# Turning V in three steps of a head, in pairs and behind the last product, in a two-layer attention and Fourier encoder

## The chip, the cores and the metric

One NeuronCore of a Trainium2 chip runs the whole program. The metric is device time in microseconds (us), from one execution of the compiled program; lower is better.

## The reference

The reference is an encoder trunk of two layers in float32, applied to a prompt of 2048 rows and a sample of 256 rows, each row 1024 wide, with the same weights. Layer 0 is differential attention with a distance penalty, layer 1 a grouped Fourier mixing. Only the attention is touched here:

```python
    proj = h @ w_in
    q, k, v, z = jnp.split(proj, 4, axis=-1)
    ...
        s = jnp.einsum('bhmqd,bhmkd->bhmqk', qb, k, preferred_element_type=f32) * scale
        ...
        s = s - (slopes[:, None, None] * dist)[None, :, None]
        p = jax.nn.softmax(s, axis=-1)
        pd = p[:, :, 0] - lam * p[:, :, 1]
        return jnp.einsum('bhqk,bhkv->bhqv', pd.astype(v.dtype), v)
```

There are 8 heads. Each has two score maps (m = 0 and 1), whose softmaxes are combined into one weight matrix `pd`, which multiplies V (128 wide).

## The kernel before

The program runs as six stages one after the other: a projection (`ia`), the attention (`attend`, tiles named `pa_...`), a projection back (`oa`), a gate projection (`fg`), the Fourier layer (`fl`), and a last projection (`of`). The change lies in `attend` alone, which in the trace runs from about 887 to 2168 us.

`attend` loops over 8 heads h and, in each, over 17 steps q = 0 to 16. A step 0 to 15 makes the scores of one block of 128 query rows against all 2048 keys. The scores of a block are four halves of 1024 columns, j = 0 to 3: halves 0 and 1 are map 0, halves 2 and 3 are map 1. Step 16 does the same for the short sample. Every engine has its own queue, written out by hand in the `step` functions, and works it off strictly in the order written:

- TensorE (PE in the profile), for each step: score halves 0 and 1 (L626, L630, with a diagonal part at L629), then `turn(0)`, `pair(0)`, `turn(1)`, half 2, `pair(1)`, `turn(2)`, half 3, `turn(3)`, `pair(2)`, `turn_value`, `pair(3)`. A `turn(c)` is four 128x128 transposes (L658) of the softmax weights of the block two steps earlier; a `pair` is two matmuls, four records (L689), of V against the turned weights of a pair of blocks. In step 1 only `turn(0)` is there; in step 3 the pairs shrink to one product for the sample (L678). `turn_value(c)` is four transposes of a 512-column chunk of V (L667), two for the last chunk, number 4. V has five chunks, 0 to 4.
- VectorE (DVE): the maximum of each half (L817), the negated maximum of each map once both its halves are in (L823), and the combination of the two maps of the block before (L855).
- ScalarE (ACT): the exponentials of the four halves (`exp(j)`, L761), which need the negated maximum of their map, and the copies that take turned blocks out of PSUM: `take(c)` (L741) for weights and `take_v(c)` (L747) for V. Its order in a step is `take(0)`, `take(1)`, `exp(0)`, `take(2)`, `exp(1)`, `take(3)`, `exp(2)`, `take_v`, `exp(3)`.
- GpSimd (POOL) scales map 1 (L894); SyncE (SP) issues the DMAs.

PSUM holds three score halves in a ring (`RING = 3`), one bank `turned` that all transposes go through, and one accumulator `o_acc`. So each turn, of weights or of V, waits until ScalarE has taken the turn before it (`turned_out`), and a score half waits for the exponential of the half three before it (`exps`). `order` lists the turns of a head in the order of TensorE's queue and `unit` numbers them; before, V's chunk t - 1 is turned in step t, for t = 1 to 5.

The turned V lies in one buffer, `vv`, which the products of the head before still read in its blocks 0 to 7 in step 1, 8 to 15 in step 2 and 16 to 17 in step 3. The products of the new head read blocks 0 to 7 in step 4 and 8 to 15 in step 5.

SyncE loads V of the next head in step 6, once the last chunk of this head's V has been turned.

Of the kernel before, what the change touches and what calls it, by code (L numbers as in the profile page):

```python
# [54 lines left out]
def hold(eng, held, sem, value):  # L55

    eng.wait_ge(sem, value)
    eng.sem_inc(held, 1)
# [334 lines left out]
def attend(nc, qk_hi, qk_lo, v_dram, o_dram, consts, lam_vectors, copies):  # L393
# [14 lines left out]
    with ExitStack() as stack:  # L408
# [61 lines left out]
        order = []  # L470
        for t in range(STEPS):
            order += [(t, "w", c) for c in range(1 if t == 1 else NC)]
            order += [(t, "v", t - 1)] if 1 <= t <= NC + 1 else []
        UNITS = len(order)
        place = {x: n for n, x in enumerate(order)}
        SKIPPED = NC + 1
# [1 line left out]
        def unit(h, t, kind, c):  # L478
            return UNITS * h + place[(t, kind, c)] - SKIPPED
# [43 lines left out]
        with nc.Block() as block:  # L523
            @block.sync
            def _(sp):
                def row(src, h, at, rows, t0, n):
                    return src[bass.ds(h, 1), at:at + rows, t0:t0 + n].rearrange("a p t -> p (a t)")

                def maps(src, h, t0, n):
                    return src[bass.ds(h, 1), :, t0:t0 + n].rearrange("a (n p) t -> p (a n) t", p=HD)  # L530

                def load_k(h, hs, n):
                    sp.dma_start(f32(ka[0:HD, hs, n]), row(qk_hi, HEADS + h, HD * n, HD, 0, S)).then_inc(k_in[hs][n], 16)
                    sp.dma_start(f32(ka[HD:P, hs, n]), row(qk_hi, HEADS + h, HD * n, HD, 0, S)).then_inc(k_in[hs][n], 16)
                    sp.dma_start(f32(kb[0:HD, hs, n]), row(qk_lo, HEADS + h, HD * n, HD, 0, S)).then_inc(k_in[hs][n], 16)

                def load_q(h, g):
                    s, t0 = g % 2, g * PAIR
                    sp.dma_start(f32(qa[0:HD, s]), maps(qk_hi, h, t0, PAIR)).then_inc(q_in[s], 16)
                    sp.dma_start(f32(qa[HD:P, s]), maps(qk_lo, h, t0, PAIR)).then_inc(q_in[s], 16)  # L540
                    sp.dma_start(f32(qb[0:HD, s]), maps(qk_hi, h, t0, PAIR)).then_inc(q_in[s], 16)
                    for n in range(2):
                        sp.dma_start(f32(qb[HD:, s, n]), row(consts["penalty"], h, 0, ALIBI, t0, PAIR)).then_inc(q_in[s], 16)
                    sp.dma_start(f32(diag[:, s]), row(consts["diag"], h, 0, P, 0, P)).then_inc(q_in[s], 16)

                def load_sample(h):
                    for dst, src, head in ((ka_s[0:HD], qk_hi, HEADS + h), (ka_s[HD:], qk_hi, HEADS + h),
                                           (kb_s[0:HD], qk_lo, HEADS + h), (qa_s[0:HD], qk_hi, h),
                                           (qa_s[HD:], qk_lo, h), (qb_s[0:HD], qk_hi, h)):
                        sp.dma_start(f32(dst), maps(src, head, T0, SHORT)).then_inc(sample_in, 16)  # L550
                    for n in range(2):
                        sp.dma_start(f32(qb_s[HD:, n]), row(consts["penalty"], h, 0, ALIBI, 0, SHORT)).then_inc(sample_in, 16)
                    sp.dma_start(f32(diag_s[:]), row(consts["diag"], h, 0, P, 0, P)).then_inc(sample_in, 16)

                def load_v(h):
                    sp.dma_start(vt[:], row(v_dram, h, 0, P, 0, T)).then_inc(v_in, 16)


                load_q(0, 0)
                load_k(0, 0, 0)  # L560
                sp.dma_start(f32(kb[HD:, 0, 0]), consts["position"]).then_inc(first_in, 16)
                sp.dma_start(f32(ident_r[:]), consts["ident"]).then_inc(first_in, 16)
                load_k(0, 0, 1)
                sp.dma_start(f32(kb[HD:, 0, 1]), consts["position"]).then_inc(first_in, 16)
                load_q(0, 1)
                lambda_load(sp, lam, lam_vectors)
                sp.dma_start(ident[:], consts["ident"]).then_inc(consts_in, 16)
                load_v(0)
                for n in range(2):
                    sp.dma_start(f32(kb[HD:, 1, n]), consts["position"]).then_inc(consts_in, 16)  # L570
                    sp.dma_start(f32(kb_s[HD:, n]), consts["position"][:, 0:SHORT]).then_inc(consts_in, 16)

                def step(h, hs, q):
                    parts = step_parts(h, q)
                    follows = not (isinstance(h, int) and h >= HEADS - 1)
                    if parts["score"] and q % 2 == 0 and q < NB and (q + 2 < NB or follows) and not (is_first(h) and q == 0):
                        hold(sp, sp_held, scores, SCORES * h + 4 * q)
                        nxt = q // 2 + 1
                        load_q(h, nxt) if nxt < NP else load_q(h + 1, 0)
                    if parts["out"]:  # L580
                        g, back = OUT_AT[q]
                        hold(sp, sp_held, o_copied, OUTS * (h - back) + g + 1)
                        if g < NP:
                            sp.dma_start(row(o_dram, h - back, 0, P, g * PAIR, PAIR), o_out[:, g % 2]).then_inc(o_stored[g % 2], 16)
                        else:
                            sp.dma_start(row(o_dram, h - back, 0, P, T0, SHORT), o_out_s[:]).then_inc(short_stored, 16)
                    if follows and q in (2, 3):

                        if not is_first(h):
                            hold(sp, sp_held, scores, SCORES * h)  # L590
                        load_k(h + 1, 1 - hs, q - 2)
                    if follows and q == 6:
                        hold(sp, sp_held, turns, unit(h, NC + 1, "v", NC) + 1)
                        load_v(h + 1)
                    if parts["score"] and q == 7:
                        if not is_first(h):
                            hold(sp, sp_held, scores, SCORES * h)
                        load_sample(h)
                    if is_first(h) and 8 <= q < 8 + len(copies):

                        hold(sp, sp_held, scores, SCORES * h + 4 * q)
                        sp.dma_start(copies[q - 8][0], copies[q - 8][1]).then_inc(copied, 16)
                run(sp, step)
                for s in range(2):
                    sp.wait_ge(o_stored[s], 16 * HEADS * NP // 2)
                sp.wait_ge(short_stored, 16 * HEADS)
                sp.wait_ge(copied, 16 * len(copies))

            @block.tensor
            def _(pe):  # L610
# [59 lines left out]
                def pair_product(h, q, quarter):  # L670
                    g, part, back = product_at(q)
                    if g == NP:

                        if quarter == 0:
                            pe.wait_ge(turned_out, unit(h, 1, "w", 0) + 1)
                            wait(pe, o_copied, OUTS * (h - back) + g)
                            for k in range(2):
                                mm = pe.matmul(o_acc[:], vv[:, NB + k], wt_s[:, k], start=k == 0, stop=k == 1)  # L678
                            mm.then_inc(pair_done, 1)
                        return  # L680
                    k0 = 8 * part + 2 * quarter
                    if k0 == 0:
                        pe.wait_ge(turned_out, unit(h, q - 1, "w", NC - 1) + 1)
                        wait(pe, o_copied, OUTS * (h - back) + g)
                    if k0 == 8 and q == 5:

                        pe.wait_ge(turned_out, unit(h, NC, "v", NC - 1) + 1)
                    for k in range(k0, k0 + 2):
                        mm = pe.matmul(o_acc[:], vv[:, k], wt[:, g % 2, k], start=k == 0, stop=k == NB - 1)  # L689
                    if k0 == NB - 2:  # L690
                        mm.then_inc(pair_done, 1)

                def step(h, hs, q):
# [18 lines left out]
                    def turn_value(c):  # L712
                        if parts["score"] and (q, "v", c) in place:
                            turn_v(h, q, c)
# [8 lines left out]
                    half(3)  # L723
                    turn(3)
                    pair(2)
                    turn_value(q - 1)
                    pair(3)
                run(pe, step)

            @block.scalar  # L730
            def _(act):
# [44 lines left out]
                def step(h, hs, q):  # L776
# [24 lines left out]
                    exp(1)  # L801
                    take(3)
                    exp(2)
                    if parts["score"] and (q, "v", q - 1) in place:
                        take_v(h, q, q - 1)
                    exp(3)
                run(act, step)

            @block.vector
# [1413 lines left out]
```

## Time and profile before

| | |
|---|---|
| time, median of 3 runs | 3218.3 us (3217.02 to 3220.71) |
| the profiled execution's own time | 3218.3 us |
| its span, first to last instruction | 3216.6 us, 1.7 us less than its time |
| mean granted TensorE clock | 0.954 of 2.4 GHz |
| busy share of the span: PE, DVE, ACT, POOL | 93%, 50%, 42%, 25% |
| transposes of V (L667) | 144, eighteen for each head |
| copies of turned V (L747) | 40, five for each head |

A matmul's end in the profile is modelled and overlaps with the start of the next one, so the length of one record is not what it costs: that is the distance from its start to the start of the next record on the engine.

### The profile page before, as it was taken

The page shows a single profiled execution, that of the slowest core. Times are in us where ns is not written, and L with a number is a line of the kernel's source. Part 1 is how long each engine was busy: PE and PEld are TensorE (multiplying, and loading weights), DVE is VectorE, ACT ScalarE, POOL GpSimd, SP SyncE. Part 2 cuts the span into 40 slices and gives each one's busy share as a digit, 9 for nine tenths or more (in the row PEclk, how much of TensorE's full clock was granted, in tenths as well). Part 3 has the DMA queues.
Part 4 walks back from the last instruction along what each step waited for, and adds up shares of the span by engine and source line. Part 5 has one row for each costly group of instructions (what it writes and reads, how often), then busy time and mean ns, then how long its engine had stood idle before and what let it go on. Part 6 is the DMA issues. An engine that isn't in the chain of part 4 may idle for free. (4 is left out here: it accounts for less than half of the span.)

```text
span 3216.6 us, 42276 instructions
## 1 busy us (share of the span) xinstructions
PE 2978.5 (93%) x15084; PEld 2491.1 (77%) x15084; DVE 1604.4 (50%) x1832; ACT 1338.7 (42%) x2294; POOL 788.4 (25%) x392
## 2 busy tenths in 40 slices
PE   6999999999689999999999999995997998996699
PEld 4888888888568787878787878873776998974587
DVE  8322221111078787778778887865873102431222
ACT  6111110011167777777777777763442322221221
POOL 1223322322012222222222222213331320220542
PEclk6999999999889999999999999997998997898799
DMA  5333332222344414141314131105553413453743
GB/s 175 121 114 117 116 112 67 68 74 67 89 120 158 102 38 101 34 101 34 101 35 101 34 100 35 48 22 177 180 187 133 162 67 105 118 163 125 251 171 107
DMA packets 226332, 340.27 MB, mean 106 GB/s; under 512 B 22315, under 2 KB 172139, under 8 KB 220668
## 3 DMA queue, kind: packets, MB, share of 16 engines
q1 hardware_dynamic: 221548, 321.23, 31.8%
q0 software_dynamic: 4608, 16.78, 2.0%
q8 instruction: 100, 1.64, 0.2%
q14 instruction: 76, 0.62, 0.1%
HBM read 224.68 MB, written 126.03 MB: 109 GB/s over the span
## 5 line engine op out<-in xcount | busy, mean ns | idle before, releaser
L817 DVE TENSOR_REDUCE pa_half_max<-pa_score 128x1 f32<-128x1024 f32 x512 | 625.3, 1222 | 234.0 <-PE pa_score L630 233.7
L761 ACT ACTIVATE pa_p<-pa_score,pa_neg_max 128x1024 f32<-128x1024 f32 x512 | 568.0, 1111 | 74.2 <-DVE pa_neg_max L823 70.7
L894 POOL TENSOR_SCALAR pa_p<-pa_p,pa_inv_sum,pa_lam_neg 128x2048 f32<-128x2048 f32 x128 | 262.5, 2051 | 1018.3 <-DVE pa_inv_sum L844 1018.3
L689 PE MATMUL pa_o_acc<-pa_wt,pa_vv 128*128 128x256 f32 x2048 | 510.3, 380 | 1.0 <-ACT pa_o_out_s L796 0.3
L626 PE MATMUL pa_score<-pa_ka,pa_qa 128*128 128x512 f32 x1024 | 455.7, 445 | 41.4 <-DMA pa_kb<-const_position 26.8
L118 PE MATMUL ia_acc<-ia_xh,ia_wh 128*128 128x512 f32 (+1 forms) x1280 | 471.2, 368 | 0.0
L119 PE MATMUL ia_acc<-ia_xl,ia_wh 128*128 128x512 f32 (+1 forms) x1280 | 471.2, 368 | 0.0
L120 PE MATMUL ia_acc<-ia_xh,ia_wl 128*128 128x512 f32 (+1 forms) x1280 | 470.8, 368 | 0.0
L630 PE MATMUL pa_score<-pa_kb,pa_qb 96*128 96x512 f32 x1024 | 423.6, 414 | 0.0
L741 ACT ACTIVATE pa_wt<-pa_turned 128x512 f32<-128x512 f32 x512 | 306.0, 598 | 259.8 <-PE pa_turned L658 258.8
L689 PEld LDWEIGHTS pa_o_acc<-pa_wt,pa_vv 128*128 128x128 f32 x2048 | 366.3, 190 | 44.5 <-ACT pa_o_out_s L796 2.1
L350 DVE TENSOR_TENSOR ia_stage<-ia_acc,ia_rstd 128x512 f32<-128x512 f32 (+1 forms) x160 | 102.1, 638 | 554.1 <-PE ia_acc L120 553.5
L658 PE MATMUL pa_turned<-pa_ident,pa_p 128*128 128x128 f32 x2048 | 315.5, 276 | 8.8 <-ACT pa_wt L741 8.0
L658 PEld LDWEIGHTS pa_turned<-pa_ident,pa_p 128*128 128x128 f32 x2048 | 239.3, 141 | 88.2 <-ACT pa_wt L741 47.6
L855 DVE SCALAR_TENSOR_TENSOR pa_p<-pa_p,pa_inv_sum 128x2048 f32<-128x2048 f32 x128 | 300.0, 2344 | 0.1
L321 ACT ACTIVATE ia_stage<-ia_stage 128x512 fp32r<-128x512 f32 (+3 forms) x120 | 70.7, 589 | 494.4 <-DVE ia_stage L350 494.4
L118 PEld LDWEIGHTS ia_acc<-ia_xh,ia_wh 128*128 128x128 f32 x1280 | 241.4, 189 | 40.4
L120 PEld LDWEIGHTS ia_acc<-ia_xh,ia_wl 128*128 128x128 f32 x1280 | 241.3, 188 | 40.2
L119 PEld LDWEIGHTS ia_acc<-ia_xl,ia_wh 128*128 128x128 f32 x1280 | 241.4, 189 | 39.9
L626 PEld LDWEIGHTS pa_score<-pa_ka,pa_qa 128*128 128x128 f32 x1024 | 196.5, 192 | 83.8 <-DMA pa_kb<-const_position 27.0
L630 PEld LDWEIGHTS pa_score<-pa_kb,pa_qb 96*128 96x128 f32 x1024 | 196.7, 192 | 34.0
L255 POOL TENSOR_TENSOR ia_wh<-ia_raw,ia_norm_w 128x1024 fp32r<-128x1024 f32 x32 | 60.5, 1890 | 581.6 <-PE ia_acc L120 572.5
(224 smaller groups left out, 4346.9 us busy)
## 6 DMA issues: line engine op xcount, KB each, us to landing
ia_raw<-attn_w_in POOLq DMA_DIRECT2D x32, 512.0 KB, 5.5
qk_hi<-ia_stage SPq DMA_DIRECT2D x64, 256.0 KB, 2.1
qk_lo<-ia_stage SPq DMA_DIRECT2D x64, 256.0 KB, 2.1
pa_ka<-qk_hi SPq DMA_DIRECT2D x32, 512.0 KB, 6.4
fl_slices<-normed SPq DMA_DIRECT2D x26, 512.0 KB, 6.5
pa_vt<-v SPq DMA_DIRECT2D x8, 1152.0 KB, 6.8
oa_b_in<-o SPq DMA_DIRECT2D x18, 512.0 KB, 5.0
oa_g_in<-attn_gate SPq DMA_DIRECT2D x18, 512.0 KB, 6.0
```

Source lines behind the costliest of these rows:

```text
L118: pe.matmul(out, a_hi(k), b_hi(k), start=first and n == 0, stop=False)
L119: pe.matmul(out, a_hi(k), b_lo(k), start=False, stop=False)
L120: mm = pe.matmul(out, a_lo(k), b_hi(k), start=False, stop=last and n == len(ks) - 1)
L626: pe.matmul(out[:, c], qa[:, s, n, at:at + P], ka[:, hs, n, cols], start=True, stop=False)
L630: mm = pe.matmul(out[:, c], qb[:, s, n, at:at + P], kb[:, hs, n, cols], start=False, stop=True)
L658: mm = pe.transpose(turned[:, x * P:(x + 1) * P], src, ident[:])
L689: mm = pe.matmul(o_acc[:], vv[:, k], wt[:, g % 2, k], start=k == 0, stop=k == NB - 1)
L741: act.activation(wt[:, s, 4 * c:4 * c + 4, at:at + P], turned[:].rearrange("p (k t) -> p k t", k=4), ACT.Copy).then_inc(turned_out, 1)
L761: act.activation(dst[:, half * HALF:(half + 1) * HALF], score[:, (4 * q + j) % RING].rearrange("p a b -> p (a b)"), ACT.Exp, bias=neg_max[ ...
L817: dve.tensor_reduce(half_max[:, q % 2, n, half:half + 1], score[:, (4 * q + j) % RING].rearrange("p a b -> p (a b)"), AX_X, ALU.max).then_ ...
L855: dve.scalar_tensor_tensor(out=a, in0=a, scalar=inv_sum[:, par, 0:1], in1=p1[:, par], op0=ALU.mult, op1=ALU.add).then_inc(weights, 1)
L894: pool.tensor_scalar(p1[:, par], p1[:, par], inv_sum[:, par, 1:2], lam["neg"][:, 0:1], ALU.mult, ALU.mult).then_inc(p1_scaled, 1)
```

## The change

V's chunks are turned in steps 1, 2 and 3 rather than in steps 1 to 5: chunks 0 and 1 in step 1, chunk 2 in step 2, chunks 3 and 4 in step 3. On TensorE they stand behind `pair(3)` at the end of the step, and on ScalarE their copies stand behind `exp(3)`. The product of step 4 waits for chunk 3 of V in place of the weights turned in step 3 (which are numbered ahead of it); the wait of the product of step 5 is gone. SyncE loads the next head's V in step 5.

```diff
         for t in range(STEPS):
             order += [(t, "w", c) for c in range(1 if t == 1 else NC)]
-            order += [(t, "v", t - 1)] if 1 <= t <= NC + 1 else []
+            order += [(t, "v", c) for c in {1: (0, 1), 2: (2,), 3: (3, 4)}.get(t, ())]
...
-                    if follows and q == 6:
-                        hold(sp, sp_held, turns, unit(h, NC + 1, "v", NC) + 1)
+                    if follows and q == 5:
+                        hold(sp, sp_held, turns, unit(h, 3, "v", 4) + 1)
                         load_v(h + 1)
...
                     if k0 == 0:
-                        pe.wait_ge(turned_out, unit(h, q - 1, "w", NC - 1) + 1)
+                        last = unit(h, 3, "v", NC - 1) if q == 4 else unit(h, q - 1, "w", NC - 1)
+                        pe.wait_ge(turned_out, last + 1)
                         wait(pe, o_copied, OUTS * (h - back) + g)
-                    if k0 == 8 and q == 5:
-
-                        pe.wait_ge(turned_out, unit(h, NC, "v", NC - 1) + 1)
...
                     turn(3)
                     pair(2)
-                    turn_value(q - 1)
                     pair(3)
+                    for c in range(NC + 1):
+                        turn_value(c)
...
                     exp(2)
-                    if parts["score"] and (q, "v", q - 1) in place:
-                        take_v(h, q, q - 1)
                     exp(3)
+                    for c in range(NC + 1):
+                        if parts["score"] and (q, "v", c) in place:
+                            take_v(h, q, c)
```

## Rows read from the trace of the kernel before

**Rows 1.** Busy time of TensorE in a stretch: its length, PE busy, PEclk, DMA share, GB/s
```profile
917.60:2168.00 1250.40, 1226.06 (x6627) 1.00 0.26 71
```

**Rows 2.** The waits of line 667: us in total, times
```profile
  ACT pa_wt L741: 24.3, 41
```

**Rows 3.** Groups by line, page: busy, mean ns, idle before and its releaser
```profile
L761 ACT ACTIVATE pa_p<-pa_score,pa_neg_max 128x1024 f32<-128x1024 f32 x512 | 568.0, 1111 | 74.2 <-DVE pa_neg_max L823 70.7
```

**Rows 4.** Timeline of TensorE, a step without V (step 6 of head 3): start, length
```profile
1422.06 0.58 PE L626 MATMUL pa_score<-pa_ka,pa_qa 128*128 128x512 f32 x1
...
1429.73 1.89 PE L689 MATMUL pa_o_acc<-pa_wt,pa_vv 128*128 128x256 f32 x8
1431.28 0.58 PE L626 MATMUL pa_score<-pa_ka,pa_qa 128*128 128x512 f32 x1
```

**Rows 5.** Timeline of all engines, end of step 1 of head 3
```profile
1380.32 0.50 PE L626 MATMUL pa_score<-pa_ka,pa_qa 128*128 128x512 f32 x1
...
1381.36 1.03 PE L689 MATMUL pa_o_acc<-pa_wt,pa_vv 128*128 128x256 f32 x4
...
1382.22 0.60 PE L667 MATMUL pa_turned<-pa_ident,pa_vt 128*128 128x128 f32 x4
...
1382.66 1.03 PE L689 MATMUL pa_o_acc<-pa_wt,pa_vv 128*128 128x256 f32 x4
...
1383.14 1.12 ACT L761 ACTIVATE pa_p<-pa_score,pa_neg_max 128x1024 f32<-128x1024 f32 x1 [1.78 <-DVE pa_neg_max L823]
...
1383.34 0.59 PE L626 MATMUL pa_score<-pa_ka,pa_qa 128*128 128x512 f32 x1
```

**Rows 6.** Timeline of TensorE, end of step 2 of head 3
```profile
1391.01 1.03 PE L689 MATMUL pa_o_acc<-pa_wt,pa_vv 128*128 128x256 f32 x4
1392.07 0.66 PE L667 MATMUL pa_turned<-pa_ident,pa_vt 128*128 128x128 f32 x4
...
1393.24 0.58 PE L626 MATMUL pa_score<-pa_ka,pa_qa 128*128 128x512 f32 x1
```

**Rows 7.** Timeline of all engines, end of step 3 and step 4 of head 3
```profile
1400.21 0.60 PE L658 MATMUL pa_turned<-pa_ident,pa_p 128*128 128x128 f32 x4
...
1400.85 0.60 ACT L741 ACTIVATE pa_wt<-pa_turned 128x512 f32<-128x512 f32 x1
1401.50 0.65 PE L667 MATMUL pa_turned<-pa_ident,pa_vt 128*128 128x128 f32 x4 [0.69 <-ACT pa_wt L741]
...
1401.91 0.48 PE L626 MATMUL pa_score<-pa_ka,pa_qa 128*128 128x512 f32 x1
1401.92 1.12 ACT L761 ACTIVATE pa_p<-pa_score,pa_neg_max 128x1024 f32<-128x1024 f32 x1 [0.47 <-DVE pa_neg_max L823]
...
1403.02 0.59 ACT L747 ACTIVATE pa_vv<-pa_turned 128x512 f32<-128x512 f32 x1
...
1404.59 0.39 ACT L796 ACTIVATE pa_o_out_s<-pa_o_acc 128x256 f32<-128x256 f32 x1
...
1405.03 1.13 PE L689 MATMUL pa_o_acc<-pa_wt,pa_vv 128*128 128x256 f32 x4
...
1412.38 0.58 PE L626 MATMUL pa_score<-pa_ka,pa_qa 128*128 128x512 f32 x1
```

**Rows 8.** Timeline of TensorE, idle times of over a microsecond, heads 0 and 5
```profile
895.07 0.79 PE L626 MATMUL pa_score<-pa_ka,pa_qa 128*128 128x512 f32 x1 [3.43 <-ACT pa_p L761]
...
896.94 0.63 PE L626 MATMUL pa_score<-pa_ka,pa_qa 128*128 128x512 f32 x1
...
908.84 0.50 PE L626 MATMUL pa_score<-pa_ka,pa_qa 128*128 128x512 f32 x1 [1.29 <-ACT pa_p L761]
...
1681.93 0.49 PE L626 MATMUL pa_score<-pa_ka,pa_qa 128*128 128x512 f32 x1 [1.76 <-issue]
```

**Rows 9.** Busy time of TensorE in two stretches, columns as in group 1
```profile
910.80:917.60 6.80, 6.40 (x21) 0.50 1.02 223
1678.80:1682.20 3.40, 1.64 (x8) 1.00 0.32 89
```

## The prediction

> **What bounds the kernel now.** I read four views. The busy times by stretch come first, because the change lies in one stage only: from 917.6 us to 2168 us, the attention from its second step on, TensorE is busy 1226 of 1250 us at the full granted clock [rows 1]. So TensorE's queue sets the pace there, and each moment in which the queue stands is paid in full unless it would have stood anyway. The second view is the waits of the line that transposes V: 24.3 us in 41 waits, all for ScalarE's copy of the turn before [rows 2]. Part of that time matmuls issued earlier were still draining, so it is an upper bound for what those waits cost. The third view is the timeline of one head, number 3, from which all durations below are taken as distances between starts. A step without V takes 1431.28 - 1422.06 = 9.22 us [rows 4]. The steps 2, 3, 4 and 5 of the same head take 9.90, 8.67, 10.47 and 9.68 us, by the first score matmul of each, at 1383.34, 1393.24, 1401.91, 1412.38 and 1422.06 [rows 4 to 7]. Last come the idle times beside the granted clock [rows 8, 9].
>
> **What is unchanged.** The transposes are as many as before (18 for each head), and so are the copies. What the change can move is only when TensorE waits. A turn of V costs TensorE 0.44 us of its queue when nothing is late (1382.22 to 1382.66) [rows 5].
>
> **Removed.** Step 5 loses its V turn, two transposes, and becomes a plain step: 9.68 to 9.22, 0.46 us less. Step 4 loses a turn of four, and with it a short wait for ScalarE. Step 4 also pays now for being too early: its first product starts at 1405.03, right behind ScalarE's copy of the sample's output, which runs from 1404.59 for 0.39 us [rows 7]. Both go when step 4 starts later, as it will; I take 10.47 to 9.22, 1.25 us less. If the lateness did not come, 0.68 would remain (the turn's 0.44 and 0.24 of waits); that is the other bound.
>
> **Step 2: one turn, moved behind the last product.** Now V starts 1.06 us behind the start of the third product, where a product alone takes 0.86 (1381.36 to 1382.22), so about 0.2 us is spent waiting for the copy of the weights' last turn [rows 5, 6]. Behind one more product that copy is done. The step becomes 9.22 plus 0.87 + 0.41 - 0.68, that is the fourth product in front of a turn (0.87, against 0.68 in front of a score half), and a turn in front of a score half (0.41, from 1401.50 to 1401.91) [rows 5, 7]: 9.82, 0.08 us less. Its copy now stands behind both exponentials of map 1. The next turn that waits for it is `turn(0)` of the following step, and two score halves lie between, some 2.2 us; I cost it at nothing, with at most 0.2 us if that cover is short.
>
> **Step 1: two turns, with ScalarE two exponentials away.** This is the large term. The third product starts at 1381.36, so with two products ahead of it chunk 0 is turned at 1383.10. Chunk 1 needs the same PSUM bank, so it waits until ScalarE has taken chunk 0, and that copy now stands behind `exp(2)` and `exp(3)`. `exp(2)` starts at 1383.14, released by VectorE's maxima and not by anything the change moves [rows 5]. An exponential takes 1.11 us [rows 3], and the next starts as it ends: `exp(3)` at 1384.25, the copy at 1385.36. A turn starts 0.65 us behind the start of the copy it waits for (1400.85 to 1401.50) [rows 7], so chunk 1 starts at 1386.01, and the first score half of step 2 at 1386.42. Before it was 1383.34: 3.08 us more. What stands behind the waiting turn in TensorE's queue is the whole next step, scores first, and behind those VectorE's maxima. Nothing overtakes.
>
> **Step 3: again two.** Chunk 3 goes where chunk 2 went, behind `turn(3)` (the pairs of this step are empty), at 1401.50, its wait of 0.69 unchanged. `exp(2)` starts at 1401.92, `exp(3)` at 1403.03, the copy at 1404.14, chunk 4 at 1404.79 [rows 3, 7]. Chunk 4 has two transposes; from 0.2 us (half of 0.41) to 0.41 lies before the next half; I take 0.28. Step 4 starts at 1405.07 and not at 1401.91: 3.16 us more. The wait of step 4's first product for chunk 3 is met before chunk 4 is even turned, so it costs nothing.
>
> **The V load.** It is issued a step earlier and needed only in the next head, some twelve steps of 9 us later. It waits for a turn of step 3 that is over by step 5, so SyncE's queue is not held. Nothing.
>
> **The sum for a head:** 3.08 - 0.08 + 3.16 - 1.25 - 0.46 = +4.45 us; seven heads, +31.2. In head 0 there are no products in steps 1 to 3, and TensorE is ahead anyway: it stands for 1.29 us in step 2 waiting for an exponential [rows 8], so most of what step 1 loses is taken back there. I give head 0 only step 3's 3.16 less 1.3 for the later steps, +1.9, with 0 and 4.45 as bounds. Sum: +33 us, clock unchanged.
>
> **The clock.** The new standstills are longer than 1.76 us, the longest idle time that I found in the attention behind head 0. By the profile's own count (a turn's record is 0.60 to 0.66 long) TensorE would be idle 2.3 us in step 1 and 2.6 us in step 3. An idle time of 1.76 us left the clock at 1.00 [rows 8, 9]. But one of 3.43 us, and then one of only 1.29 us with smaller ones near it, lie right ahead of stretches where it was low: 910.8 to 917.6 was at 0.50, that is 1.2 GHz, though TensorE was busy 6.40 of the 6.80 us [rows 8, 9]. So 2.3 and 2.6 lie between a case that kept the clock and one that lost it. The price of one loss: a score half takes 1.87 us at the low clock (895.07 to 896.94) and 1.04 at the full one (1380.32 to 1381.36) [rows 5, 8], so 44% of the low stretch is lost, 1.5 us for a stretch of half that of [rows 9] and 3.0 for as long a one. I take it that somewhat under half of the 16 standstills, 6, lose it, at 1.5 us each: +9 us. The bounds are 0 and 16 x 1.5 = 24 (taking every standstill at the shorter stretch).
>
> The Trainium skill (TensorE: Matmul & The Clock Gate, Part 1) says that an idle array is gated to half clock and that activity releases it. The low stretches behind [rows 8]'s first and third row agree with it.
>
> **Forecast:** 3218.3 (the profiled execution's time, which is also the median) + 33 + 9 = 3260 us.
>
> **Rivals.**
> *The clock holds.* The same standstills, no clock loss: 3251 us. For it: 1.76 us of idle time did no harm. Against: the new ones are a third to a half longer and come in pairs, 18 us apart.
>
> *Only the round trip is paid.* If ScalarE took chunk 0 and 3 at once, a second turn would start 1.29 us behind the first (1400.21 to 1401.50) [rows 7]. Step 1 would cost 1383.10 + 1.29 + 0.41 - 1383.34 = 1.46 and step 3 1401.50 + 1.29 + 0.28 - 1401.91 = 1.16, a head 1.46 + 1.16 - 0.08 - 1.25 - 0.46 = +0.83, the whole 3225 us. That needs `exp(2)` to start later than the turned chunk is ready; in [rows 5] it starts 0.04 us behind the turn's start and in [rows 7] 0.42 behind, both ahead of a turn's end, and the copy stands behind it in the queue in any case. Little speaks for it.
>
> The Trainium skill (Perfetto Trace Analysis, Matmuls) advises that independent groups rotate through different PSUM banks so that one's evacuation overlaps the next one's matmuls. Two turns back to back through one bank go against it, and by that rule alone the price would be this rival's 1.29 us; the row agrees on the round trip, and the queue order adds the rest.
>
> *Nothing new is lost, and the savings stay: faster.* The mechanism: TensorE's standstill behind chunk 0 and chunk 3 falls where the next step's scores would have stood anyway, waiting for the exponentials to free the score ring. Then steps 2, 4 and 5 still give back 0.08 + 0.68 + 0.46 = 1.22 us a head (step 4 by its other bound, as nothing is late), 3208.5 us. It decides if the next step's first half would have waited until `exp(3)` was done. But the first half needs only `exp(1)`, and it starts at 1383.34 and 1401.91, while `exp(2)` has only begun [rows 5, 7]; and the steps after 5 have no slack in which to catch up, as each is TensorE's queue from end to end (9.22 us) [rows 4].
>
> **How the numbers follow.** Standstills with some clock loss 0.58; standstills with the clock kept 0.33; round trip only 0.04; faster 0.03; no change 0.02 (0.2% is 6.4 us, about what a measurement of this kernel can tell from none). The range for 8 in 10 takes the two first cases with their bounds: low 3245 (33 less 4 for head 0 and step 4's other bound, and a little more), high 3275 (33 + 24). The round trip rival at 3225 lies on that bound, so half of its chance goes to either side. So faster 0.03, same 0.04, slower 0.93.
>
> **What would show it.** In the changed kernel's waits, line 667 should wait for ScalarE's copy of V, 16 times, some 2.3 to 2.7 us each, about 38 us in all, and the 24.3 us of [rows 2] should shrink to the eight waits behind `turn(3)` in step 3, about 6 us. Step 1 should be 3.1 us longer, step 3 should take 11.8 us, step 4 9.2 and step 5 9.2. The granted clock of the attention should fall from 1.00 to 0.99. I am wrong if ScalarE's copy of chunk 0 or 3 starts ahead of `exp(3)`'s end, if step 4 keeps its 10.47, or if the clock falls after every standstill or stays low for long.

## The result: 57 us slower, of which about 30 us are standstills and about 24 us clock

| | before | after |
|---|---|---|
| time, median | 3217.66 us (3216.23 to 3220.71, 4 runs) | 3274.62 us (3273.77 to 3275.41, 4 runs) |
| ratio, from all timed runs | | 1.0175, 95% interval 1.0163 to 1.0187 |
| span of the profiled execution | 3216.6 us | 3273.6 us |
| attention, start of the first score matmul to start of the last product | 1281.4 us (886.7 to 2168.1) | 1336.0 us (889.1 to 2225.1) |

Of the 57.0 us that the span grew, 54.6 lie in the attention; 2.3 lie ahead of it, and nothing is left for what follows. The 2.3 are scatter and not the change: in the nine profiles of this document the attention starts anywhere from 886.7 to 890.0 us, though nothing ahead of it was altered. The forecast was 3260 us, in a range of 3245 to 3275, so the time lies within half a microsecond of the range's upper end.

The first view is again the busy times by stretch (length, PE busy, PEclk, DMA share, GB/s), here of the changed kernel:

```profile
917.60:2225.00 1307.40, 1246.92 (x6643) 0.98 0.25 68
1240.60:1244.00 3.40, 3.40 (x12) 0.50 0.85 188
1264.40:1267.80 3.40, 3.40 (x12) 0.51 1.07 215
...
1428.30:1435.10 6.80, 5.26 (x16) 0.50 0.97 213
```

[rows 1] had 1226 us busy of 1250 at a clock of 1.00. Now 60 us stand and not 24, and busy time itself has grown by 21 us for nearly the same matmuls, as part of them ran at 1.2 GHz. A mean of 0.98 over 1307 us is some 52 us at half clock; the granted clock of the trace has 14 low stretches between 920 and 2225 us, twelve of 3.4 us and two of 6.8, 54 us in all. The last three rows are three of them, in heads 2 and 3. The long one began while TensorE still stood, so only 5.26 of its 6.80 us are work.

The waits of the line that transposes V, in the same view as [rows 2] (us in total, times), show what TensorE and its weight loads now wait for. This view counts a wait of a matmul and the wait of its weight load as two:

```profile
  ACT pa_vv L746: 85.4, 32
  ACT pa_wt L740: 14.5, 18
```

and the list of all waits splits off the matmuls' own part (total, times, longest), 40.8 us in 16 waits where 38 in 16 were forecast:

```profile
PE pa_turned L667 <- ACT pa_vv L746: 40.8, 16, 3.9
...
PE pa_turned L667 <- ACT pa_wt L740: 6.2, 9, 0.7
```

The longest, 3.9 us, is in step 1 of head 0; the fourteen of heads 1 to 7 are 2.2 to 2.6. The second row answers to the forecast that the 24.3 us of [rows 2] would shrink to eight waits and about 6 us. In the view of [rows 2] they shrank to 14.5 in 18. The 6.2 in 9 are the matmuls alone, and the kernel before had exactly the same:

```profile
PE pa_turned L667 <- ACT pa_wt L741: 6.2, 9, 0.7
```

So what went away were waits of weight loads; the forecast had taken the two counts for one.

The timeline of step 1 of head 2 answers to [rows 5]:

```profile
1235.77 1.89 PE L687 MATMUL pa_o_acc<-pa_wt,pa_vv 128*128 128x256 f32 x8
...
1237.50 0.60 PE L667 MATMUL pa_turned<-pa_ident,pa_vt 128*128 128x128 f32 x4
1237.56 1.11 ACT L760 ACTIVATE pa_p<-pa_score,pa_neg_max 128x1024 f32<-128x1024 f32 x1 [1.79 <-DVE pa_neg_max L823]
...
1238.66 1.10 ACT L760 ACTIVATE pa_p<-pa_score,pa_neg_max 128x1024 f32<-128x1024 f32 x1
...
1239.75 0.59 ACT L746 ACTIVATE pa_vv<-pa_turned 128x512 f32<-128x512 f32 x1
1240.40 1.01 PE L667 MATMUL pa_turned<-pa_ident,pa_vt 128*128 128x128 f32 x4 [2.30 <-ACT pa_vv L746]
1241.06 0.78 PE L626 MATMUL pa_score<-pa_ka,pa_qa 128*128 128x512 f32 x1
```

The order is to be read down the start times: chunk 0 is turned at 1237.50, `exp(2)` runs, then `exp(3)`, only then the copy of chunk 0, and 0.65 us behind its start chunk 1. The second turn starts 2.90 us behind the first. And the last two rows are already slow: 1.01 us where the turn before it has 0.60, 0.78 for a score matmul where [rows 5] has 0.50. The end of step 3 answers to [rows 7]:

```profile
1260.20 0.66 PE L667 MATMUL pa_turned<-pa_ident,pa_vt 128*128 128x128 f32 x4 [0.69 <-ACT pa_wt L740]
...
1260.62 1.11 ACT L760 ACTIVATE pa_p<-pa_score,pa_neg_max 128x1024 f32<-128x1024 f32 x1 [0.47 <-DVE pa_neg_max L823]
...
1261.73 1.10 ACT L760 ACTIVATE pa_p<-pa_score,pa_neg_max 128x1024 f32<-128x1024 f32 x1
...
1262.82 0.59 ACT L746 ACTIVATE pa_vv<-pa_turned 128x512 f32<-128x512 f32 x1
1263.46 0.44 PE L667 MATMUL pa_turned<-pa_ident,pa_vt 128*128 128x128 f32 x2 [2.60 <-ACT pa_vv L746]
1263.66 0.49 PE L626 MATMUL pa_score<-pa_ka,pa_qa 128*128 128x512 f32 x1
```

Here the two turns of V are 3.26 us apart. The lengths of the steps 1 to 5 of head 2, each from its first score matmul to the next step's, are the measure used for the kernels below (us; `vload6` has 11.85, 11.18, 11.59, 10.70 and 9.24):

| kernel | step 1 | 2 | 3 | 4 | 5 | sum |
|---|---|---|---|---|---|---|
| before | 8.75 | 9.91 | 8.63 | 10.47 | 9.68 | 47.4 |
| after | 12.07 | 11.01 | 11.59 | 10.65 | 9.21 | 54.5 |
| `filled` | 11.82 | 9.69 | 11.59 | 9.13 | 9.20 | 51.4 |
| `copy_first` | 10.71 | 9.65 | 10.54 | 10.60 | 9.24 | 50.7 |
| `old_place` | 10.73 | 9.84 | 10.75 | 10.51 | 9.24 | 51.1 |
| `turn_last` | 8.86 | 9.64 | 8.55 | 10.33 | 9.45 | 46.8 |
| `both_last` | 8.85 | 10.23 | 8.55 | 10.51 | 9.47 | 47.6 |
| `spread` | 8.88 | 9.70 | 8.53 | 10.12 | 9.13 | 46.4 |

### The profile page after: what moved, and what is told of

Same layout as the page of the kernel before. It is cut to its first block and busy times, and to the rows that moved or that the text cites. A ratio compares the mean times of both kernels' runs of the same rounds, so it can differ in the third digit from the quotient of the medians.

```text
span 3273.6 us, 42276 instructions
## 1 busy us (share of the span) xinstructions
PE 2995.3 (91%) x15084; PEld 2511.9 (77%) x15084; DVE 1605.8 (49%) x1832; ACT 1341.3 (41%) x2294; POOL 788.7 (24%) x392
## 5 line engine op out<-in xcount | busy, mean ns | idle before, releaser
L626 PE MATMUL pa_score<-pa_ka,pa_qa 128*128 128x512 f32 x1024 | 462.4, 452 | 39.9 <-DMA pa_kb<-const_position 27.0
L630 PE MATMUL pa_score<-pa_kb,pa_qb 96*128 96x512 f32 x1024 | 433.6, 423 | 0.0
L658 PEld LDWEIGHTS pa_turned<-pa_ident,pa_p 128*128 128x128 f32 x2048 | 241.7, 142 | 89.7 <-ACT pa_wt L740 47.4
```

Source lines behind the costliest of these rows:

```text
L626: pe.matmul(out[:, c], qa[:, s, n, at:at + P], ka[:, hs, n, cols], start=True, stop=False)
L630: mm = pe.matmul(out[:, c], qb[:, s, n, at:at + P], kb[:, hs, n, cols], start=False, stop=True)
L658: mm = pe.transpose(turned[:, x * P:(x + 1) * P], src, ident[:])
```

## The experiments

Ratios are to the kernel before, timed on the same chip in the same session. Where two kernels of different sessions are compared, it is by these ratios.

**Filling the standstill: `filled`.** TensorE is kept at work during 1.3 us of each wait, with transposes that write the same values to the same place again; nothing else changes.

```diff
-                    for x in range(4 if c < NC else 2):
+                    for x in [0, 1, 2, 3] * (4 if c in (0, 3) else 1) if c < NC else [0, 1]:
```

Expected: 

> The changed kernel, but the four transposes of chunk 0 and of chunk 3 are done four times over, into the same place with the same data, so that TensorE works through 1.3 us of each standstill. Theory A (the loss is the wait for ScalarE plus the clock that is lost behind it): the distances between the two V turns stay at 2.9 and 3.3 us, the low stretches behind them go, and the time falls by the 20 us that the trace lets me put down to the clock, to about 3254 us, ratio 1.011. Rival C (the clock falls anyway): about 3275 us. Rival D (the standstill is not a wait for ScalarE, TensorE's own queue is what is long): each of 16 grows by 1.3 us, 3295 us.

Measured: 3251.63 us (3248.88 to 3254.91), ratio 1.0094, interval 1.0077 to 1.0111, against 1.0175 for the changed kernel. The step 1 of its head 2:

```profile
1231.30 1.91 PE L667 MATMUL pa_turned<-pa_ident,pa_vt 128*128 128x128 f32 x16
1231.36 1.12 ACT L760 ACTIVATE pa_p<-pa_score,pa_neg_max 128x1024 f32<-128x1024 f32 x1 [1.79 <-DVE pa_neg_max L823]
...
1232.46 1.10 ACT L760 ACTIVATE pa_p<-pa_score,pa_neg_max 128x1024 f32<-128x1024 f32 x1
...
1233.55 0.59 ACT L746 ACTIVATE pa_vv<-pa_turned 128x512 f32<-128x512 f32 x1
1234.20 0.66 PE L667 MATMUL pa_turned<-pa_ident,pa_vt 128*128 128x128 f32 x4 [0.99 <-ACT pa_vv L746]
```

and the busy times of its attention, columns as above:

```profile
917.60:2200.00 1282.40, 1242.48 (x6810) 1.00 0.25 69
```

The second turn still starts 2.90 us behind the first, though 192 transposes more were done. So the distance between the two turns is set by ScalarE, and not by how much TensorE has to do. The clock stayed at 1.00 (one low stretch of 3.4 us is left behind 920 us, and it is not at a standstill of V), and the attention is 1311.5 us long and not 1336.0: 24.5 us came back with the clock, and 30.1 us remain of the change. Head 0 blurs this split, because `filled` ran less of head 0 at the low clock than either of the others did (6.8 us ahead of 920 us, for 17.0 in both). Heads 1 to 7 are cleaner: of their 48.9 us, 27.0 are standstills less savings, and 21.9 are clock, 1.5 of them behind a standstill that is not V's and that `filled` shares. Rival C and D fall. The Trainium skill (Perfetto Trace Analysis, Matmul Optimizations) advises matmuls back to back in batches because the engine scales its power with its use. A granted clock of 0.98 against 1.00 for the same useful work is in line with the advice; no run here shows the power.

**ScalarE's order: `copy_first`.**

```diff
                     exp(2)
+                    mine = [c for c in range(NC + 1) if parts["score"] and (q, "v", c) in place]
+                    for c in mine[:1]:
+                        take_v(h, q, c)
                     exp(3)
-                    for c in range(NC + 1):
-                        if parts["score"] and (q, "v", c) in place:
-                            take_v(h, q, c)
+                    for c in mine[1:]:
+                        take_v(h, q, c)
```

Expected: 

> The changed kernel with one thing altered: ScalarE copies the first chunk of a step between exp(2) and exp(3), where it did before the change, and only the second chunk behind exp(3). Theory A (the second turn stands because the copy is queued behind two exponentials, and the long standstill then costs clock): the distance between the two V turns falls from 2.90 to 1.8 us in step 1 and from 3.26 to 2.2 us in step 3, 16 x 1.1 = 18 us, and with idle times of 1.2 to 1.5 us the clock mostly holds, another 15 to 20 us: about 3238 us, ratio to the kernel before 1.006. Rival B (only the one PSUM bank matters, its round trip is what is paid): distances and time stay, 3275 us. Rival C (the order on ScalarE matters, the clock loss does not depend on the length of the standstill): 18 us less, 3257 us, with as many low stretches as now.

Measured: 3245.97 us (3239.01 to 3250.32), ratio 1.0066, interval 1.0049 to 1.0083. Its step 1 in head 2:

```profile
1230.62 0.60 PE L667 MATMUL pa_turned<-pa_ident,pa_vt 128*128 128x128 f32 x4
1230.68 1.11 ACT L760 ACTIVATE pa_p<-pa_score,pa_neg_max 128x1024 f32<-128x1024 f32 x1 [1.78 <-DVE pa_neg_max L825]
...
1231.78 0.59 ACT L746 ACTIVATE pa_vv<-pa_turned 128x512 f32<-128x512 f32 x1
1232.26 1.12 ACT L760 ACTIVATE pa_p<-pa_score,pa_neg_max 128x1024 f32<-128x1024 f32 x1
1232.42 0.66 PE L667 MATMUL pa_turned<-pa_ident,pa_vt 128*128 128x128 f32 x4 [1.20 <-ACT pa_vv L746]
```

The distance is 1.80 us, one exponential less, as theory A had it; in step 3 it is 2.16, and the clock is low right behind it (second view: length, PE busy, PEclk, DMA share, GB/s):

```profile
1250.61 0.66 PE L667 MATMUL pa_turned<-pa_ident,pa_vt 128*128 128x128 f32 x4 [0.69 <-ACT pa_wt L740]
...
1252.77 0.61 PE L667 MATMUL pa_turned<-pa_ident,pa_vt 128*128 128x128 f32 x2 [1.51 <-ACT pa_vv L746]
```

```profile
1252.90:1256.30 3.40, 3.40 (x10) 0.50 1.00 198
```

Rival B (only the bank's round trip is paid) falls: the same bank, and a ratio of 1.0066 for 1.0175. Rival C (the clock is lost as often whatever the standstill's length) falls too, but so does the "mostly holds" of theory A. The clock came back only by half: in heads 1 to 7 none of the seven standstills in step 1 was followed by a low stretch, five of the seven in step 3 were. That is why step 4 still takes 10.60 and not 9.1. What this run does not test is the bank itself: no run turned V through a second one, so that two turns would not wait for each other there is not shown.

**The place alone: `old_place`.** The change's schedule, but the first chunk of a step is turned ahead of the last product again:

```diff
                     pair(2)
+                    for c in chunks[:1]:
+                        turn_value(c)
                     pair(3)
-                    for c in range(NC + 1):
+                    for c in chunks[1:]:
                         turn_value(c)
```

with `chunks` the chunks of the step, and ScalarE's order as in `copy_first`.

Expected: 

> The schedule of the change (chunks 0 and 1, 2, 3 and 4 in steps 1, 2, 3) with the first chunk of a step back ahead of the last product and its copy between exp(2) and exp(3); the second chunk stays behind. Theory A: in step 1 the second turn starts about 1.4 us after TensorE has issued what is ahead of it, in step 3 as in copy_first; the clock holds; steps 1 and 3 cost 2.0 us each over the kernel before, steps 2 to 5 give back 1.7: about 2.2 us a head, 3236 us, ratio 1.006. Rival E (the placement behind the last product, not the pairing, is what costs): close to the kernel before, 3218 us.

Measured: 3245.61 us (3242.40 to 3248.65), ratio 1.0071, interval 1.0054 to 1.0087. That is `copy_first` again, and it should be: where the first of two turns stands is of no matter, as the second waits for the copy behind `exp(2)` in either. Rival E falls: with the old place the pairing still costs 0.7%. The clock was lost here in six of seven steps 3, where I had expected it to hold. With it the 3236 us are missed: the time is 9.6 us above, and 5 us by the ratio (1.0071 of 3218.3 is 3241).

**The load of V: `vload6`.**

```diff
-                    if follows and q == 5:
+                    if follows and q == 6:
```

Expected: 

> The changed kernel with the next head's V loaded in step 6 as before. Theory A: the load was never late, so 3275 us, ratio 1.0175 unchanged. Rival F (the load a step earlier crowds out the loads of Q or K): some of the 57 us comes back.

Measured: 3274.80 us (3272.60 to 3278.54), ratio 1.0167, interval 1.0150 to 1.0184. No difference from the change's 1.0175 can be told; the load costs nothing.

**One chunk a step, behind the last product: `turn_last` and `both_last`.** Both start from the kernel before, with its schedule. `turn_last` moves one line:

```diff
                     pair(2)
-                    turn_value(q - 1)
                     pair(3)
+                    turn_value(q - 1)
```

`both_last` also moves `take_v` behind `exp(3)`.

Expected of the first: 

> The kernel before, with one line moved: TensorE turns V's chunk behind the fourth product and not ahead of it; one chunk in each of the steps 1 to 5 as before, ScalarE's order as before. Theory A (behind the fourth product the copy of the turn before is done, ahead of it not): steps 2, 4 and 5 lose the 0.2 us that the V turn stands and some of the wait behind it, 0.6 to 0.7 us a head, 5 us: 3213 us, ratio 0.998 to 0.999. Rival E (the place behind the last product costs): slower than before, at or above 3225 us.

Expected of the second: 

> As turn_last, and ScalarE's copy of V moved behind exp(3) as in the change, still one chunk in each of the steps 1 to 5. Theory A: where one chunk is turned in a step nothing waits for its copy until two score halves later, except in step 4, whose first weight turn comes early behind the short step 3 and now waits for the copy: from 0 to 0.7 us a head more than turn_last, 3213 to 3219 us, ratio 0.998 to 1.000. Rival E (a copy behind both exponentials is what costs 3 us each time, paired or not): 3 us for each of five steps, more than 3300 us.

Measured: `turn_last` 3213.61 us (3211.47 to 3218.03), ratio 0.9978, interval 0.9969 to 0.9987; `both_last` 3221.70 us (3218.89 to 3224.93), ratio 1.0002, interval 0.9993 to 1.0012. So the first half of the change, TensorE's part of the placement, is worth a gain by itself. The waits of the V line in `turn_last` are down to the ones behind `turn(3)` in step 3 (us, times, matmuls and weight loads together), where [rows 2] had 24.3 in 41; as in the changed kernel, only waits of weight loads went:

```profile
  ACT pa_wt L741: 14.5, 18
```

ScalarE's part loses that again, 8 us, and so `both_last` lies 3 us above the 3213 to 3219 that were expected of it. I had looked for the loss in step 4, which grows by 0.18 us; most of it is in step 2, which goes from 9.64 to 10.23 us, as the first weight turn of step 2 waits for the copy of chunk 0 that now ends behind `exp(3)`. In `both_last`, head 3:

```profile
1390.23 0.59 ACT L747 ACTIVATE pa_vv<-pa_turned 128x512 f32<-128x512 f32 x1
1390.87 0.42 PEld L658 LDWEIGHTS pa_turned<-pa_ident,pa_p 128*128 128x128 f32 x4 [0.77 <-ACT pa_vv L747]
```

**A version meant to beat both the kernel before and the changed one: `spread`.** From the changed kernel; the schedule is `{1: (0, 1), 2: (2,), 3: (3,), 4: (4,)}`, and

```diff
                     turn(2)
+                    if q == 1:
+                        turn_value(0)
                     half(3)
...
-                    for c in range(NC + 1):
+                    for c in range(1, NC + 1):
                         turn_value(c)
...
                     take(3)
+                    if parts["score"] and q == 1:
+                        take_v(h, q, 0)
                     exp(2)
-                    exp(3)
-                    for c in range(NC + 1):
+                    for c in range(1, NC + 1):
                         if parts["score"] and (q, "v", c) in place:
                             take_v(h, q, c)
+                    exp(3)
```

with SyncE's hold on chunk 4 in step 4.

Expected: 

> A version meant to beat both: chunk 0 is turned in step 1 in the slot of the missing turn(2), where TensorE stands for 0.5 us waiting for exp(0), and copied in the slot of take(3); chunk 1 behind the last product of step 1; chunk 2 behind that of step 2; chunk 3 in step 3; chunk 4 behind the last product of step 4; the copies of chunks 1 to 4 between exp(2) and exp(3). No two turns of V follow each other. Theory A: step 1 stays near 8.8 us with two chunks, step 2 at 9.7, step 3 at 8.65, step 4 near 10.1, step 5 at 9.2, 1.0 us a head less than before, no low clock: about 3210 us, ratio 0.997. Rival G (two chunks in step 1 cost whatever their place): step 1 grows by 2 us or more and the whole is slower than before.

Measured: 3211.90 us (3207.47 to 3214.13), ratio 0.9969, interval 0.9958 to 0.9979. Step 1 of head 3, all engines:

```profile
1379.32 0.60 PE L667 MATMUL pa_turned<-pa_ident,pa_vt 128*128 128x128 f32 x4
1379.47 1.10 ACT L762 ACTIVATE pa_p<-pa_score,pa_neg_max 128x1024 f32<-128x1024 f32 x1
1379.68 0.51 PE L626 MATMUL pa_score<-pa_ka,pa_qa 128*128 128x512 f32 x1
...
1380.56 0.59 ACT L748 ACTIVATE pa_vv<-pa_turned 128x512 f32<-128x512 f32 x1
1380.72 1.89 PE L687 MATMUL pa_o_acc<-pa_wt,pa_vv 128*128 128x256 f32 x8
...
1382.44 0.60 PE L667 MATMUL pa_turned<-pa_ident,pa_vt 128*128 128x128 f32 x4
1382.50 1.11 ACT L762 ACTIVATE pa_p<-pa_score,pa_neg_max 128x1024 f32<-128x1024 f32 x1 [1.34 <-DVE pa_neg_max L827]
1382.80 0.48 PE L626 MATMUL pa_score<-pa_ka,pa_qa 128*128 128x512 f32 x1
```

Two chunks are turned in the step, and it takes 8.90 us for 8.75 with one. The copy of chunk 0 runs at 1380.56, while a score half and two products lie between the two turns, so nothing waits. Rival G falls: it is not two chunks in a step that cost, but two in a row. Whether `spread` is also faster than `turn_last` is open: the intervals of 0.9969 and 0.9978 overlap.

## Why the prediction held, and where its terms were off

The mechanism was right in the main, and the sum came out only just: the standstills were forecast 3 to 4 us too dear, the clock 15 us too cheap, and the time fell on the last half microsecond of the range.

*What sets the pace, and the place of the loss.* Right: all but 2.4 of the 57 us are in the attention, and the steps 6 to 14 are still 9.2 us, in every head but for one step of head 0 in either kernel.

*The standstill of step 1.* Right: forecast 3.08 us more, and a distance of 2.91 between the two turns (1383.10 to 1386.01); measured 2.90, and the step from 8.75 to 11.82 where the clock held (3.07). `filled` and `copy_first` show that the wait is for ScalarE's copy and that an exponential ahead of it is 1.1 us of it.

*The standstill of step 3.* Right, a little too large: forecast 3.16 us, measured 2.96 (8.63 to 11.59). Chunk 4's two transposes take 0.20 us and not 0.28 (1263.46 to 1263.66), and the two turns are 3.26 us apart and not 3.29; the other 0.09 lie ahead of chunk 3's turn, and their cause is open.

*Steps 2, 4 and 5.* With the clock held (`filled`), step 2 gives back 0.22 us for 0.08, step 4 1.34 for 1.25 and step 5 0.48 for 0.46. A head costs 3.9 us and not 4.45 (head 1, `filled` against before: 161.05 less 157.15). The sum without the clock was 33 us; `filled`'s attention is 30.1 us longer. In heads 1 to 7 it is 27.0 us (without 1.5 for the one low stretch), where 31.2 were forecast.

*Head 0.* Forecast 1.9 us; `filled` has 1.65 (164.0 less 162.35), with less low clock than the kernel before. The changed kernel has 5.75 there. That the other 4.1 are clock is not shown: only one low stretch there, 1.5 us, is new against the kernel before, and its first standstill, 3.95 us, is longer than any that was reckoned with.

*The clock: the mis-sized term.* The prediction took 6 of the 16 new standstills to lose it, at 1.5 us: 9 us. Of the 14 in heads 1 to 7, 12 were followed by a low stretch; with one behind step 3 of head 0 and one at the branch of the loop over heads it came to 14 stretches, 54 us in all, and 54 by 44% is 24 us. The mechanism was right, and so was the price of a stretch. It was the count that missed, and with it the granted clock, 0.98 where 0.99 was forecast. The count also differs between profiles of what is in effect one kernel: `vload6` has 9 of 14 where the changed kernel has 12. That the term ended on its bound of 24 is luck in part. The bound counted 16 stretches of 3.4 us behind standstills of V; there were 13, two of them twice as long, and one elsewhere, and neither of these last two kinds is in the bound. The rival in which the clock holds (3251 us) is near what `filled` measures: 3251.6, or by its ratio 3249.

The step that misled is the use of 1.76 us as a case that kept the clock [rows 8, 9]. It was one case that happened to keep it. The same kind of standstill, ahead of head 3 and again ahead of head 5, stands where the program branches back: heads 1 to 6 run in a loop whose body is two heads. Ahead of head 3 it lost the clock in the changed kernel:

```profile
1386.24 0.50 PE L626 MATMUL pa_score<-pa_ka,pa_qa 128*128 128x512 f32 x1 [1.88 <-issue]
...
1387.43 0.63 PE L626 MATMUL pa_score<-pa_ka,pa_qa 128*128 128x512 f32 x1
```

*The rivals.* The round trip alone is refuted by the 2.90 us; the faster case by each of the 16 waits. The load of V was rightly at nothing (`vload6`). Two standstills of a head were said to come 18 us apart; that was their distance before they were there, and it is 23 us (1240.40 to 1263.46).

*ScalarE's copy behind both exponentials "at nothing" in step 2.* Right for that copy: the step that waits for it, step 3, takes 8.55 us in `both_last` as in `turn_last`. It does not hold of each step: the copy of step 1 costs step 2 0.59 us there, and the whole placement 8 us.

## What to carry to other kernels

In this kernel, where all transposes go through one PSUM bank, a turn cost little while other matmuls lay between it and the turn before, and up to three microseconds where none did, as the engine that empties the bank had other work queued ahead of the copy. So put other matmuls between two turns, and keep long instructions of the emptying engine out from between a turn and its copy. Look for slots where the busy engine stands anyway; one chunk in such a slot and the rest behind the last product, with their copies between the two exponentials, made the kernel 0.3% faster; two in a row, with their copies behind both, made it 1.75% slower. And price a new standstill of TensorE twice, once for its length and once for the clock behind it; here the second was about four fifths of the first.

## What the runs showed of the hardware

All counts are of heads 1 to 7, and the idle times are the profile's.

- A standstill of TensorE of 2.3 or 2.6 us between dense matmuls was followed by 1.2 GHz in 12 of 14 cases of the changed kernel and in 9 of 14 of `vload6`.
- Shorter ones were not safe either. Those of step 3 in `copy_first` and `old_place`, 1.51 us, lost the clock in 11 of 14 cases. Those of step 1 in the same two kernels, 1.20 us, lost it in none of 14, and those of step 3 in `filled`, 1.3 us, in none of 7.
- Length may not be all of it: in step 3 TensorE had also stood for 0.3 and 0.69 us shortly before, in step 1 only once, for 0.14. But `filled` had the same two short ones ahead of its 1.3 us in step 3. No run separates the two.
- The standstill at the loop's branch, 1.5 to 2.1 us ahead of heads 3 and 5, each with one of 0.74 us some 4 us before it, lost the clock in 7 of 16 cases, two in each of the eight profiles besides that of the kernel before, and in neither of the two cases there. One loss costs 1.5 us (step 0 of head 3 goes from 9.12 to 10.68 us). That may be one source of the scatter of a few us between runs of one kernel.
- Transposes that only repeat work kept the clock up: `filled` did 192 more than the changed kernel, had no low stretch behind the standstills of V in heads 1 to 7 where the changed kernel had 12, and was 0.8% faster.
